# Early weight blocks spread among the projection loads, and every other late FFN block on a second DMA queue

## The diff under test

The place `split2` (the end of the split buffers) becomes an eighth early place: the narrow units, 512 columns each, from unit 88 on, now keep both halves in one slot of `w_hi`, which leaves the back of `w_lo` unused. The early blocks are issued one by one behind the projection blocks 40, 46, 52, 60, 68, 93, 97 and 101, where before seven stood together ahead of the last eight projection blocks. From block 152 (N_PROJ + 44) on, SyncE issues the even blocks only, and ScalarE the odd ones, ahead of each chunk's activation, up to 12 blocks beyond the chunk's last gate-up block.

```diff
-EARLY_PLACES = ["extra0", "extra1", "own0", "own1", "ring1", "spare", "own2"]
-FREED_PLACES = [*(f"big{i}" for i in range(RAW_BIG)), "ring0", "split0", "split1", "split2", "part0", "part1"]
+EARLY_PLACES = ["extra0", "extra1", "spare", "own0", "own1", "ring1", "own2", "split2"]
+FREED_PLACES = [*(f"big{i}" for i in range(RAW_BIG)), "ring0", "split0", "split1", "part0", "part1"]
...
+TWO_QUEUES = N_PROJ + 2 * len(PLACES)
+EARLY_AT = [40, 46, 52, 60, 68, 93, 97, 101]
...
+        def split_slots(u):
+
+            n, s = unit_cols(u), SLOT * (u % SPL)
+            if u < N_WIDE:
+                return w_hi[:, s:s + n], w_lo[:, s:s + n]
+            return w_hi[:, s:s + n], w_hi[:, s + n:s + 2 * n]
...
-                if place[:-1] == "split":
+                if place in ("split0", "split1"):
 
                     sp.wait_ge(unit_done, OUT_UNIT0)
+                if place == "split2":
+
+                    sp.wait_ge(unit_done, N_WIDE)
...
-            first, early = N_PROJ + len(EARLY_PLACES), N_PROJ - 8
-            for b in [*range(early), *range(N_PROJ, first), *range(early, N_PROJ), *range(first, len(BLOCKS))]:
+            for b in range(N_PROJ):
                 load(b)
+                if b in EARLY_AT:
+                    load(N_PROJ + EARLY_AT.index(b))
+            for b in range(N_PROJ + len(EARLY_PLACES), len(BLOCKS)):
+                if b < TWO_QUEUES or b % 2 == 0:
+                    load(b)
...
+            issued = TWO_QUEUES
             for c in range(N_CHUNKS):
 
+                ahead = min(len(BLOCKS), BLOCK_OF[FFN_UNIT0 + GU_END[c]] + 13)
+                for b in range(issued, ahead):
+                    if b % 2:
+                        dst, ready, before = block_slot(b)
+                        act.wait_ge(unit_done, BLOCKS[before][-1] + 1)
+                        act.dma_start(dst, block_source(b)).then_inc(ready, 16)
+                issued = max(issued, ahead)
                 act.wait_ge(unit_done, FFN_UNIT0 + GU_END[c] + 1)
```

More of the change, by code:

```diff
@@ L181 @@
     _last[_p] = N_PROJ + _i
+TWO_QUEUES = N_PROJ + 2 * len(PLACES)
+EARLY_AT = [40, 46, 52, 60, 68, 93, 97, 101]
+assert len(EARLY_AT) == len(EARLY_PLACES)
 BLOCK_OF = {u: i for i, b in enumerate(BLOCKS) for u in b}
@@ L613, in w_tiles @@
             def w_tiles(u, a, b):
-                s = SLOT * (u % SPL)
-                return w_hi[:, s + a:s + b], w_lo[:, s + a:s + b]
+                hi, lo = split_slots(u)
+                return hi[:, a:b], lo[:, a:b]
             def mm_unit(u, acc, own, first, last):
@@ L1027, in hi_half @@
                 act.wait_ge(block_slot(b)[1], block_at[b])
-                s = SLOT * (u % SPL)
-                fn(w_hi[:, s:s + unit_cols(u)], raw_unit(u), ACT.Copy).then_inc(hi_done, 1)
+                fn(split_slots(u)[0], raw_unit(u), ACT.Copy).then_inc(hi_done, 1)
             chain = [0]
@@ L1337, in lo_half @@
                 dve.wait_ge(hi_done, u + 1)
-                s = slice(SLOT * (u % SPL), SLOT * (u % SPL) + unit_cols(u))
-                tt(w_lo[:, s], raw_unit(u), w_hi[:, s].bitcast(F32), ALU.subtract).then_inc(lo_done, 1)
+                hi, lo = split_slots(u)
+                tt(lo, raw_unit(u), hi.bitcast(F32), ALU.subtract).then_inc(lo_done, 1)
             def x_split(k):
```

## What the kernel has to compute

```python
u = rms_norm(h, norm_mix[l])
p = u @ w_in[l]                                   # all heads
...
mix = jnp.concatenate([o_fox, o_gdn.astype(o_fox.dtype), o_mem], axis=-1)
h = h + mix @ w_out[l]                            # 2048 x 2048
gate, up = jnp.split(rms_norm(h, norm_ffn[l]) @ w_gate_up[l], 2, axis=-1)   # 2048 x 11264
h = h + (jax.nn.silu(gate) * up) @ w_down[l]      # 5632 x 2048
```

## The kernel as it stood

| what | value |
|---|---|
| median of 3 runs | 957.44 us (956.74 to 987.95) |
| the profiled execution | 964.2 us, span 962.4 us, cores 953.5 to 962.4 us |
| PE busy | 813.8 us (85%) |
| DVE busy, ACT busy | 325.9 us (34%), 270.3 us (28%) |
| DMA moved | 223.11 MB, mean 232 GB/s |
| the chain that ended last | PE 55%, DMA 34%, DVE 7%, ACT 2% |

### One profiled run, no edit

How to read it: one execution, slowest core, us unless ns; L and a number is a source line. 1 busy time by engine, 2 the same in 40 slices (tenths; PEclk the granted TensorE clock), 3 DMA queues, 4 the chain that set the end, 5 groups by cost and what they waited for, 6 DMA issues and landing times.

```text
span 962.4 us, 12034 instructions; the slowest of 8 cores (953.5 to 962.4 us)
## 1 busy us (share of the span) xinstructions
PE 813.8 (85%) x5044; PEld 513.0 (53%) x5044; DVE 325.9 (34%) x555; ACT 270.3 (28%) x459; POOL 57.5 (6%) x85
## 2 busy tenths in 40 slices
PE   1998899999999999999599888999766666666666
PEld 1778899888878887767476543333211111111111
DVE  2666766558353657345165421100000000000000
ACT  5755566355444355333233210100000000000000
POOL 0220000001100002000000200000000000000000
PEclk9998999999999999999799775999999999999999
DMA  8735676453333431217628999899999999999997
GB/s 269 216 112 158 180 214 207 148 172 111 97 109 114 133 122 45 72 45 228 206 88 277 336 342 320 269 334 347 343 323 343 345 337 325 346 345 333 336 343 284
DMA packets 40966, 223.11 MB, mean 232 GB/s; under 512 B 5467, under 2 KB 5723, under 8 KB 21201
## 3 DMA queue, kind: packets, MB, share of 16 engines
q1 hardware_dynamic: 37760, 216.55, 67.8%
q10 hardware_dynamic: 3153, 5.80, 2.5%
HBM read 221.77 MB, written 0.56 MB: 231 GB/s over the span
## 4 chain that ended last, share of the span: by engine, by line
PE 55%; DMA 34%; DVE 7%; ACT 2%; issue 1%; SPq 0%; ACTq 0%; DVEq 0%
DMA w_raw<-in_w_gate_up 14%; PE psum L609 10%; PE psum L622 10%; PE psum L610 9%; PE psum L611 9%; DMA split_raw<-in_w_down 7%; DMA tokens<-in_w_gate_up 4%; DMA split_raw<-in_w_gate_up 3%; DMA own_raw<-in_w_down 3%; DMA w_raw<-in_w_proj 2%; PE psum L881 2%; DMA tokens<-in_x 2%; PE psum L865 1%; PE psum L628 1%; PE psum L627 1%
## 5 line engine op out<-in xcount | busy, mean ns | idle before, releaser
L1339 DVE TENSOR_TENSOR w_lo<-w_raw,w_hi 128x1024 fp32r<-128x1024 f32 (+1 forms) x128 | 137.6, 1076 | 81.2 <-ACT w_hi L1029 81.2
L609 PE MATMUL psum<-x_hi,w_hi 128*128 128x512 f32 x384 | 160.8, 419 | 0.0
L610 PE MATMUL psum<-x_lo,w_hi 128*128 128x512 f32 x384 | 151.6, 395 | 0.0
L611 PE MATMUL psum<-x_hi,w_lo 128*128 128x512 f32 x384 | 151.6, 395 | 0.0
L1029 ACT ACTIVATE w_hi<-w_raw 128x1024 fp32r<-128x1024 f32 (+1 forms) x128 | 117.8, 922 | 115.7 <-PE psum L628 40.5
L1641 DVE TENSOR_TENSOR act_prod<-psum,work 128x256 f32<-128x256 f32 x11 | 4.7, 424 | 321.0 <-ACT work L1319 321.0
L609 PEld LDWEIGHTS psum<-x_hi,w_hi 128*128 128x128 f32 x384 | 73.2, 191 | 18.9 <-issue 4.4
L1314 ACT ACTIVATE work<-psum,small 128x512 f32<-128x512 f32 x11 | 7.6, 687 | 269.3 <-PE psum L622 269.3
L611 PEld LDWEIGHTS psum<-x_hi,w_lo 128*128 128x128 f32 x384 | 72.9, 190 | 16.6
L610 PEld LDWEIGHTS psum<-x_lo,w_hi 128*128 128x128 f32 x384 | 73.4, 191 | 11.4
L622 PE MATMUL psum<-big_raw,work 128*64 128x512 f32 x240 | 56.3, 600 | 23.5 <-DMA big_raw<-in_w_gate_up 23.5
(11 more groups left out here) (292 smaller groups left out, 1083.6 us busy)
## 6 DMA issues: line engine op xcount, KB each, us to landing
w_raw<-in_w_proj SPq DMA_DIRECT2D x108, 512.0 KB, 4.0
big_raw<-in_w_gate_up SPq DMA_DIRECT2D x30, 1024.0 KB, 33.0
big_raw<-in_w_down SPq DMA_DIRECT2D x18, 1024.0 KB, 33.0
tokens<-in_w_gate_up SPq DMA_DIRECT2D x16, 1024.0 KB, 32.5
split_raw<-in_w_gate_up SPq DMA_DIRECT2D x12, 1024.0 KB, 29.7
extra_raw<-in_w_gate_up SPq DMA_DIRECT2D x10, 1024.0 KB, 33.7
out_raw<-in_w_gate_up SPq DMA_DIRECT2D x9, 1024.0 KB, 34.2
big_raw<-in_w_out SPq DMA_DIRECT2D x8, 1024.0 KB, 12.2
```

The lines of the kernel that those rows point to most:

```text
L609: mm(dst, ahi, bhi, start=first, stop=False)
L610: mm(dst, ahi, blo, start=False, stop=False)
L611: return mm(dst, alo, bhi, start=False, stop=last)
L1339: tt(w_lo[:, s], raw_unit(u), w_hi[:, s].bitcast(F32), ALU.subtract).then_inc(lo_done, 1)
```

## Expected

The prediction took DMA to bound the kernel from 510 us to the end, and TensorE before that except at one stall. Sum: 957.4 - 17.8 - 3 - 3.1 = 933.5 us, range 924 to 944.

## Measured

Faster: a run takes 1.1% less time than it did.

| kernel | us, median | ratio to before |
|---|---|---|
| before | 957.62 | |
| changed | 946.83 (946.29 to 948.75) | 0.9894, 95% interval 0.9875 to 0.9913 |

The change makes the kernel faster by 10.8 us, not by 24; 946.8 us lies above the range of 924 to 944. The gain is 1.1%, and the forecast had given a chance of 0.24 to a time within 2%. The profiled executions differ by more, 964.2 against 946.78 us, since the one of before was itself almost 7 us slower than its median; sizes are therefore taken from times, and from stretches of the two traces.

The account below looks back on a forecast made before the run.

Parts of the forecast that it names:

- the stall of the projection behind seven early blocks: Projection, block issued at 450.27 us behind seven 1 MB early blocks: spreading them removes 17.8 us of DMA waiting.
- The slow clock after the stall: Projection, ten us after the stall: TensorE at clock 0.70 did about 7 us of work, so 3 us more go.
- Spreading hides the early loads between projection loads: Projection blocks 40 to 101: DMA moves only 55 to 56 GB/s, so each early block's 3.1 us hides between loads.
- The eighth early block: DMA-bound stretch: 1 MB moved out of it, 1.05 MB over 338 GB/s, saves 3.1 us.
- The second queue: FFN blocks from 28 on, every other through ScalarE's queue: bytes stay, DMA share already 1.00, no gain.
- one more block at the end: Very end: two blocks landing together may leave TensorE one more, 2.4 us (four matmuls of 0.6 us), in range only.
- late turns of ScalarE: FFN chunk ends: ScalarE issues up to 13 blocks, 40 us, beyond, so its late turns should not starve TensorE.
- TensorE is busy about two thirds of the time in the DMA-bound stretch: From 510 us to the end: TensorE busy about two thirds of the time, waiting for blocks while DMA limits.

## Review

### Why the prediction missed

**Main cause.** The forecast was 933.5 us and the change measured 946.8, against 957.6 before. The term that failed is the largest one: the stall of the projection behind seven early blocks was taken as 17.8 us, the length of the DMA wait on the chain. That row runs from the issue of the block to its landing. TensorE worked on units that were already split for the first 9 us of it, and its own row shows 9.46 us idle. Between two marks in the projection that enclose the stall, the kernel before took 39.1 us on that core and the changed one 29.6 us, 9.5 us less; over the eight cores the stall cost 7.5 to 9.9 us, 8.7 in the mean. A run bears the reading out: with four of the early blocks still in one lump at the old place (eight early blocks, one queue) the kernel took 944.2 and 945.3 us, the same as with all of them spread (944.3 and 944.8, on another chip), though a reckoning by the chain's row would charge that lump 17.8 - 3 x 3.1 = 8.5 us. Only the part of the wait that outlasts the work TensorE still holds costs anything.

**The slow clock after the stall** was forecast at 3 us. Between the next two marks the kernel before took 27.8 to 29.3 us on the eight cores and the changed one 25.7 us: 3.0 us in the mean, as said.

**Spreading hides the early loads between projection loads** was forecast as free. It is not, at the first of them: that block is issued behind projection block 40, where DMA moved 216 GB/s already, and not the 55 GB/s of the stretch that the forecast read, 350 to 430 us. On core 0 the next projection block then stood on the chain for 8.19 us, TensorE waited 1.9 us, and the projection ran 3.2 us late from there; over the eight cores it ran between 3.2 us late and 2.6 us early, 0.9 us late in the mean. With the first early block behind block 52 instead, and one queue, the wait was gone on core 0, the projection was back on time, and the kernel took 943.6 us (942.1 to 943.9), against 944.6 with the first behind block 40: 1 us less, or 2 by the ratios to before, measured on two chips.

So the DMA-bound stretch began 9.7 us earlier on core 0 (497.7 against 507.4 us) and 10.8 us in the mean of the eight cores, not 21. Spreading seven early blocks, on one queue, gave 949.1 us, 8.8 us off the 957.9 us of before; where the other 2 us of the earlier start went is open.

**The eighth early block** was forecast at 3.1 us, its bytes over the rate. With eight instead of seven the time fell from 949.1 to 944.6 us. The mechanism held; the runs gave 4.5 us, and two runs each don't tell this from 3.1.

**The second queue** was forecast at no gain, and this held for the rate: core 0 moved 341 GB/s from 620 to 920 us with two queues and 341 with one. The Trainium skill says the same (DMA: Bandwidth & Descriptors, Issuing engines are not separate DMA queues): loads issued by either engine run on the same 16 DMA engines, and a second issuer saves only the time to issue. The trace agrees, with a DMA share of 1.00 either way. But it wasn't free, as the sum had it. Added alone to the kernel before, it took the time to 962.4 us, ratio 1.0046 (1.0019 to 1.0073); on top of the early part it took 944.6 to 946.8 us. The forecast had put one more block at the end, as four matmuls of 0.6 us, in its range only; it also expected late turns of ScalarE, up to 13 blocks ahead, not to starve TensorE (the loop goes to 12 ahead and takes every other one). The trace shows more drain: before, one 1 MB block of work was left after the last wait (eight records in the trace, 1.95 us of TensorE); with the change it was three on most cores and seven on cores 3 and 4. Three cost nothing that shows in the two traces: from the first load into the places that the projection frees last to TensorE's last matmul those cores took 440.1 to 441.3 us, and the cores of the same kernel with one queue 439.2 to 442.9. The cores with seven took 444.4 and 446.0 us, and core 3 was the slowest of the changed kernel's trace. But the drain is not all of it: with the last 20 blocks in order on one queue one block was left everywhere, and the time was 945.6 us, only 1.2 us less. Where the rest of the 2 to 5 us goes is open.

By times, the parts are: spreading -8.8 us, the eighth block -4.5, the second queue +2.2. They are steps of one series of kernels, so their sum, -11.1 us, is the whole change by construction, with a median of 957.9 us for the kernel before. The forecast had -20.8, -3.1 and 0. The direction was right. (That TensorE is busy about two thirds of the time in the DMA-bound stretch holds from 620 us on; from 510 to 600 us it was busy 79 of 90 us. The sum doesn't use it.) Of the miss of 13 us some 12 lie in the first of these: about 9 in the stall, about 1 in the early loads, about 2 unexplained. The rest is the second queue's 2.2 us, less the 1.4 us by which the eighth block gave more than forecast.

### What to carry to other kernels

A DMA wait on the chain of waits is as long as from issue to landing; what its removal gave here is the idle time of the engine that sets the pace (TensorE's 9.5 us, not the 14.5 us for which ScalarE waited to split the block), read from that engine's own row or from marks on both sides of the wait, and the slow clock behind it. Look at the DMA load at each place where a moved transfer will go, not at that of the last one alone. In this kernel one queue kept the DMA share at 1.00; a second one added no bandwidth and brought blocks out of the order in which they are needed. Before blocks are counted from matmuls in a trace, see how many records one of them leaves: here two.

### What the runs showed of the hardware

TensorE's granted clock in the DMA-bound stretch, 620 to 920 us, was 0.98 to 1.00 on all cores before. With two queues it was 0.90 to 0.94 on seven of eight cores, where TensorE worked in bursts between waits of some 35 us for an odd block; the matmuls of the gate and up blocks in the big places took a mean of 664 ns on its slowest core, against 600 ns before. The full clock is 2.4 GHz, and the mean of a stretch mixes it with time at 1.2 GHz. It is no sure sign of the queue: with one queue and eight early blocks six cores stood at 0.99 or 1.00 and two at 0.92, with 660 ns for the same matmuls on the slowest core, and with seven early blocks four cores stood at 0.95 or 0.96. As DMA set the pace at 341 GB/s in both, the time shows no price for it that could be told apart.
